# Placing every second pair's triangle in the other half for solve and apply, and moving a copy and the gate, in a hybrid RWKV-7 and attention layer

**Profiler page.** One profiled execution on the slowest core, in us unless ns is written; L12 is line 12 of the kernel. 1 busy time (PEld: TensorE's weight loads), 2 busy tenths in 40 slices (PEclk: granted clock), 3 DMA queues, 4 the chain that ended last, 5 costly groups with the idle time before them and its releaser, 6 DMA issues.

```text
span 1502.4 us, 37104 instructions
## 1 busy us (share of the span) xinstructions
PE 1450.3 (97%) x15784; PEld 1381.8 (92%) x15784; DVE 722.9 (48%) x1216; ACT 555.2 (37%) x1105; POOL 159.9 (11%) x172
## 2 busy tenths in 40 slices
PE   6999999889999999899899999999999999999998
PEld 5999999777888877799899999999999999999998
DVE  6214333657788775434554334543344433453335
ACT  7444121346666565533432232223322233222321
POOL 3000000223344341321100000000000000000000
PEclk9999999989999999999999999999999999999999
DMA  7121110000000012221221101101011011111003
GB/s 196 52 52 29 56 42 28 18 7 4 4 4 4 4 32 67 71 70 43 79 62 29 56 28 56 56 28 55 28 56 56 28 41 43 56 48 35 28 1 119
DMA packets 82201, 66.60 MB, mean 44 GB/s; under 512 B 14625, under 2 KB 74187, under 8 KB 82091
## 3 DMA queue, kind: packets, MB, share of 16 engines
q1 hardware_dynamic: 80187, 64.39, 14.4%
q10 hardware_dynamic: 1840, 0.53, 0.2%
q0 software_dynamic: 64, 0.03, 0.0%
HBM read 59.55 MB, written 5.44 MB: 43 GB/s over the span
## 4 chain that ended last, share of the span: by engine, by line
PE 50%; DVE 0%; ACT 0%; issue 0%
PE bank L116 17%; PE bank L118 17%; PE bank L117 17%; PE bank L2526 1%; DVE xn L2235 0%; ACT upper L2242 0%; DVE proj L2454 0%; DVE a_low L2248 0%; PE bank L2213 0%; ACT proj L2223 0%; DVE hT L2443 0%; ACT proj L2225 0%; DVE r_low L2248 0%
## 5 line engine op out<-in xcount | busy, mean ns | idle before, releaser
L116 PE MATMUL bank<-upper,w_first 128*128 128x384 f32 (+1 forms) x840 | 275.6, 328 | 4.3 <-DVE a_low L2248 2.9
L118 PE MATMUL bank<-upper,w_first 128*128 128x384 f32 (+1 forms) x840 | 274.0, 326 | 0.0
L2443 DVE TENSOR_TENSOR hT<-hT,bank 128x384 f32<-128x384 f32 (+1 forms) x384 | 198.2, 529 | 122.1 <-PE bank L118 119.7
L116 PE MATMUL bank<-u_hi,dw_hi 128*128 128x384 f32 (+1 forms) x768 | 250.7, 326 | 0.0
L118 PE MATMUL bank<-u_hi,dw_lo 128*128 128x384 f32 (+1 forms) x768 | 250.4, 326 | 0.0
L117 PE MATMUL bank<-u_lo,dw_hi 128*128 128x384 f32 (+1 forms) x768 | 250.3, 326 | 0.0
L2436 DVE TENSOR_TENSOR u_lo<-xn,u_hi 128x320 fp32r<-128x320 f32 (+1 forms) x96 | 51.5, 536 | 293.2 <-ACT u_hi L2398 293.2
L116 PEld LDWEIGHTS bank<-upper,w_first 128*128 128x128 f32 x840 | 157.7, 188 | 5.6 <-DVE a_low L2248 3.2
L118 PEld LDWEIGHTS bank<-upper,w_first 128*128 128x128 f32 x840 | 157.7, 188 | 0.0
L2380 ACT ACTIVATE dw_hi<-proj 128x1024 fp32r<-128x1024 f32 x32 | 32.2, 1053 | 303.3 <-PE bank L118 302.6
L116 PEld LDWEIGHTS bank<-u_hi,dw_hi 128*128 128x128 f32 x768 | 144.2, 188 | 0.0
(11 more groups left out here) (341 smaller groups left out, 2549.0 us busy)
## 6 DMA issues: line engine op xcount, KB each, us to landing
w_stage<-in_w_up SPq DMA_DIRECT2D x32, 512.0 KB, 4.5
proj<-in_w_down SPq DMA_DIRECT2D x32, 512.0 KB, 3.9
proj<-in_x SPq DMA_DIRECT2D x18, 512.0 KB, 5.2
w_stage<-in_w_in SPq DMA_DIRECT2D x16, 512.0 KB, 3.7
w_stage<-in_w_in SPq DMA_DIRECT2D x8, 256.0 KB, 4.2
out_y_prompt<-w_stage SPq DMA_DIRECT2D x4, 512.0 KB, 2.9
w_stage<-in_w_out SPq DMA_DIRECT2D x6, 256.0 KB, 2.9
w_stage<-in_w_out SPq DMA_DIRECT2D x12, 128.0 KB, 3.3
```

What stands on the lines that cost most here:

```text
L116: pe.matmul(out, hi, x_hi, start=first, stop=False)
L118: return pe.matmul(out, lo, x_hi, start=False, stop=last)
L2443: dve.tensor_tensor(hT[:, m, c:c + n], hT[:, m, c:c + n], bank[dn_bank(b, j)][:, 0:n], ALU.add).then_inc(dn_add.sem, 1)
```

**Timings so far.**

| what | value |
|---|---|
| median of 3 runs | 1507.22 us (1506.02 to 1513.04) |
| the profiled execution: its time, its span | 1504.19 us, 1502.4 us |
| granted clock of TensorE, mean | 0.991 |
| TensorE busy, TensorE weight loads | 1450.3 us (97%), 1381.8 us (92%) |
| VectorE busy | 722.9 us (48%) |
| ScalarE busy | 555.2 us (37%) |
| GpSimd busy | 159.9 us (11%) |
| apply's products, first and last start | 321.4 us and 587.7 us |

**Reference program.**

```python
def wkv_step(S, inp):
    r_t, w_t, k_t, v_t, a_t, b_t = inp
    sa = jnp.einsum('bhij,bhj->bhi', S, a_t)
    S = S * w_t[:, :, None, :] + sa[..., None] * b_t[:, :, None, :] + v_t[..., None] * k_t[:, :, None, :]
    return S, jnp.einsum('bhij,bhj->bhi', S, r_t)

# in rwkv7_time_mix: a_t is -kk, b_t is kk * a; the bonus, the norm of y and the gate follow
S_fin, y = lax.scan(wkv_step, wkv0, (rh, wh, kh, vh, -kk, kk * ah))
y = ((y - mean) * lax.rsqrt(var + LNX_EPS)) * lnx_w + lnx_b
out = (y + bonus) * g
```

**Change tried.** In `solve` and `apply` the even pairs of heads keep chunk `e` in half `e`, and the odd pairs work with the other half: `pairs` writes the odd pairs' first triangle in the other half of the partitions (two products in place of one), `turn_keys` turns their keys there (two half-wide products in place of a transpose), and the result of solve comes out there; apply brings it back. The order of the products goes over even and odd pairs in turn, so that the four quarters follow each other. The bank of `z` becomes two, `z0` and `z1`, and so does its copy. On ScalarE `applied` goes ahead of `turned_hats`; on TensorE `out_gate` goes ahead of `read_inner`.

```diff
--- before.py
+++ after.py
@@ -779,7 +779,7 @@
 
 SCHEDULE = [("zw*", 7), ("za*", 6), ("kk*", 7), ("p1", 5), ("cen^", 3), ("t1", 6), ("pt1^", 1), ("pm1^", 4), ("p2", 5), ("s0a", 2), ("s0b", 7), ("vt", 0),
             ("t2", 6), ("o1^", 4), ("p3", 5), ("kk'", 1), ("asq", 1), ("t3", 6), ("tr_v", 2), ("tr_a", 7), ("p4", 5),
-            ("var^", 1), ("t4", 6), ("bon", 4), ("p5", 5), ("z", 2), ("t5", 6), ("tr_b", 7), ("tr_k", 1), ("s1a", 0), ("s1b", 5),
+            ("var^", 1), ("t4", 6), ("bon", 4), ("p5", 5), ("z0", 2), ("z1", 0), ("t5", 6), ("tr_b", 7), ("tr_k", 1), ("s1a", 0), ("s1b", 5),
             ("wu0", 2), ("wu1", 6), ("pt0", 4), ("pm0", 7), ("q0", 1), ("q1", 3), ("gate^", 5), ("tg0", 0), ("tg1", 2), ("o0", 6),
             ("ab0'", 7), ("ab1'", 4), ("st0", 0), ("ak0'", 6), ("ak1'", 5), ("y0", 1), ("zw''", 7), ("za''", 4), ("st1", 2), ("y1", 3)]
 
@@ -870,6 +870,10 @@
 
         return ap.rearrange("p (x t) -> p x t", x=2)
 
+    def of_pairs(tile, odd):
+
+        return tile[:].rearrange("p (a b c) d -> p b a c d", a=2, b=2)[:, odd]
+
     def attends(j, e):
         return j + e > 0
 
@@ -935,6 +939,18 @@
                     mm = pe.transpose(out(name)[:, P * p:P * p + P], src[:, p], ident[:])
                 mm.then_inc(full(name), 1)
 
+            def turn_keys(j):
+                pe.wait_ge(f.read_of("tr_a"), f.before("tr_a", j))
+                A = ARs[j % 2][:, :, 0:P]
+                for p in range(4):
+                    to = out("tr_a")[:, P * p:P * p + P]
+                    if p % 2:
+                        for e in range(2):
+                            mm = pe.matmul(to[chunk[1 - e]], A[:, p, chunk[e]], ident[:], start=True, stop=True)
+                    else:
+                        mm = pe.transpose(to, A[:, p], ident[:])
+                mm.then_inc(full("tr_a"), 1)
+
             def turn_hats(j):
                 pe.wait_ge(bh_ok.sem, bh_ok.n(j))
                 turn(j, "tr_b", bh[:])
@@ -949,13 +965,14 @@
                     for e in range(2):
                         for hp in range(2):
                             rows = chunk[hp]
-                            mm = pe.matmul(both(out(f"{part}{hp}'")[chunk[e], P * p:P * p + P]), lhs[rows, p, chunk[e]],
-                                           both(ARs[j % 2][rows, p])[:, :, chunk[e]], start=True, stop=True)
+                            to, keys, queries = out(f"{part}{hp}'"), lhs[rows, p, chunk[e]], both(ARs[j % 2][rows, p])[:, :, chunk[e]]
+                            if part == "ab" and p % 2:
+                                pe.matmul(to[chunk[1 - e], P * p:P * p + 64], keys, queries[:, 0], start=True, stop=True)
+                                mm = pe.matmul(to[chunk[e], P * p + 64:P * p + P], keys, queries[:, 1], start=True, stop=True)
+                            else:
+                                mm = pe.matmul(both(to[chunk[e], P * p:P * p + P]), keys, queries, start=True, stop=True)
                             if p == 3 and e == 1:
                                 mm.then_inc(full(f"{part}{hp}'"), 1)
-
-            def heads(g):
-                return enumerate(range(g, 8, 2))
 
             def level_p(j, l):
 
@@ -1066,23 +1083,31 @@
 
                 pe.wait_ge(f.read_of("ak1'"), f.nth("ak1'", j - 1))
                 pe.wait_ge(f.read_of("tr_v"), f.nth("tr_v", j))
-                pe.wait_ge(f.read_of("z"), f.before("z", j))
-                for h in range(8):
-                    for e in range(2):
-                        mm = pe.matmul(out("z")[chunk[e], 64 * h:64 * h + 64], Ak[chunk[e], 0, h], vtok[chunk[e], 64 * h:64 * h + 64],
-                                       start=True, stop=True)
-                mm.then_inc(full("z"), 1)
+                for odd in range(2):
+                    pe.wait_ge(f.read_of(f"z{odd}"), f.before(f"z{odd}", j))
+                for n in range(4):
+                    for odd in range(2):
+                        h = 4 * (n // 2) + 2 * odd + n % 2
+                        for e in range(2):
+                            mm = pe.matmul(out(f"z{odd}")[chunk[e ^ odd], 64 * n:64 * n + 64], Ak[chunk[e], 0, h],
+                                           vtok[chunk[e], 64 * h:64 * h + 64], start=True, stop=True)
+                        if n == 3:
+                            mm.then_inc(full(f"z{odd}"), 1)
 
             def apply(j):
                 pe.wait_ge(f.read_of("tr_a"), f.nth("tr_a", j))
-                pe.wait_ge(f.read_of("z"), f.nth("z", j))
+                for odd in range(2):
+                    pe.wait_ge(f.read_of(f"z{odd}"), f.nth(f"z{odd}", j))
+                    pe.wait_ge(f.read_of(f"wu{odd}"), f.before(f"wu{odd}", j))
                 pe.wait_ge(f.read_of("t5"), f.nth("t5", j))
-                for g in range(2):
-                    pe.wait_ge(f.read_of(f"wu{g}"), f.before(f"wu{g}", j))
-                    for n, h in heads(g):
+                for n in range(4):
+                    for odd in range(2):
+                        h = 4 * (n // 2) + 2 * odd + n % 2
                         for e in range(2):
-                            mm = pe.matmul(out(f"wu{g}")[chunk[e], P * n:P * n + P], XT[chunk[e], h], AZ[chunk[e], h], start=True, stop=True)
-                    mm.then_inc(full(f"wu{g}"), 1)
+                            mm = pe.matmul(out(f"wu{odd}")[chunk[e], P * n:P * n + P], XT[chunk[e ^ odd], h], AZ[chunk[e ^ odd], h],
+                                           start=True, stop=True)
+                        if n == 3:
+                            mm.then_inc(full(f"wu{odd}"), 1)
 
             def read_inner(j):
 
@@ -1202,7 +1227,7 @@
                     pe.sem_inc(full("asq"), 1)
                 level_t(j, 3)
                 turn(j, "tr_v", v_in(j))
-                turn(j, "tr_a", ARs[j % 2][:, :, 0:P])
+                turn_keys(j)
                 level_p(j, 4)
                 if not first:
                     out_var(j - 1, j)
@@ -1215,9 +1240,9 @@
                 scores(j, 1)
                 apply(j)
                 turn_probs(j, 0)
-                read_inner(j)
                 if not first:
                     out_gate(j - 1, j)
+                read_inner(j)
                 transfers(j)
                 attend(j, 0)
                 if not last:
@@ -1430,13 +1455,16 @@
                 act.activation(yq[:], yq[:], ACT.Exp, scale=-0.5).then_inc(yrs.sem, 1)
 
             def solved(j):
-                act.wait_ge(f.full_of("z"), f.nth("z", j))
-                act.activation(AZ[:, :, 64:P], h4(out("z")[:]), ACT.Copy).then_inc(read("z"), 1)
+                for odd in range(2):
+                    act.wait_ge(f.full_of(f"z{odd}"), f.nth(f"z{odd}", j))
+                    act.activation(of_pairs(AZ, odd)[:, :, :, 64:P], out(f"z{odd}")[:, 0:256].rearrange("p (a c d) -> p a c d", a=2, c=2),
+                                   ACT.Copy).then_inc(read(f"z{odd}"), 1)
 
             def applied(j):
-                for g in range(2):
-                    act.wait_ge(f.full_of(f"wu{g}"), f.nth(f"wu{g}", j))
-                    act.activation(WU[:, group[g]], q4(out(f"wu{g}")[:]), ACT.Copy).then_inc(read(f"wu{g}"), 1)
+                for odd in range(2):
+                    act.wait_ge(f.full_of(f"wu{odd}"), f.nth(f"wu{odd}", j))
+                    act.activation(of_pairs(WU, odd), out(f"wu{odd}")[:].rearrange("p (a c d) -> p a c d", a=2, c=2),
+                                   ACT.Copy).then_inc(read(f"wu{odd}"), 1)
 
             def y_out(j):
                 if j > 0:
@@ -1488,8 +1516,8 @@
                     prep_exp(j + 1)
                 else:
                     outp.weights_upper(act, 1)
+                applied(j)
                 turned_hats(j)
-                applied(j)
                 probs_turned(j, 0)
                 probs(j, 1)
                 attended(j, 0)
```

**After the run.** New time over old: 1.0089, so slower.

The changed kernel takes 1521.35 us (median of 5 runs, 1517.93 to 1523.31), the kernel before 1507.22 us (1504.72 to 1513.04). The ratio is 1.0089, with a 95% interval from 1.0066 to 1.0113: it became slower by 0.9%, where 0.6% faster was forecast.

The account below looks back on a forecast made before the run. TensorE was taken to bound the head stage; a net 1.0 to 1.15 us per tile over nine tiles, less 0.1 to 0.2 per tile for VectorE, gave 8.7 us saved: 1498.5 us, between 1494.5 and 1503.5.

Parts of the forecast that it names:

- What solve and apply save: Head stage, each tile: using all four quarters makes solve 0.48 us and apply 0.96 us, 0.60 and 0.90 us less.
- TensorE sets the pace: Head stage: TensorE runs without a gap through solve, hats' turns, scores and apply, busy 2.00 of 2.00 us.
- The copy's move and the gate fill that wait: Before read: with apply's copy ahead of the hats', the gate fills the time read would wait for ScalarE; no size given.
- The gate only changes place: Head stage: the gate's product is merely moved and no added time is counted for it.
- The keys' turn: Key transposes: two of four become four half-wide products of two records, 0.26 to 0.4 us more per tile.
- The pairs: Split half of the pairs: the same columns stream in more records, about 0.05 us more.
- VectorE as the rival: Head stage: VectorE's masks and sums become the limit, TensorE waits, 0.3 us per tile remain, 1504.5 us; no separate chance.

**Why the prediction was wrong.**

The main cause: neither part of the change gains anything, since what the quarters save on TensorE (1.2 us per tile) is lost in waits for ScalarE's copies and for the program itself, and in a dearer turn of the keys. The quarters alone took 1515.95 us and the two moves alone 1516.34 us, against 1508.01 us for the kernel before; both together took 1521.35 against 1507.22 us, an outcome to which the prediction gave a chance of 0.05. The largest single piece that a run isolates is the move of apply's copy ahead of the hats' copies (the hats are two sets of keys that TensorE turns and ScalarE copies, `btok` and `ktok`): with it alone undone the changed kernel fell by 8.8 us, to 1512.51 us.

- **What solve and apply save: right.** The prediction took 0.60 us off solve and 0.90 us off apply in each tile, from the pace of a stage that uses all four quarters. In one tile solve went from 1.08 to 0.62 us and apply from 1.86 to 0.98 us, 1.34 us together. The median stretch from the bonus to the end of apply shrank by 1.16 us only, since in some tiles TensorE waits 0.2 to 0.3 us for its program in solve or right behind it; with 128 instructions added ahead of the tiles, so that its program came in at other places, the stretch shrank by 1.33 us.
- **TensorE sets the pace: wrong, and the step that failed first.** The prediction read this from TensorE's busy time, 2.00 of 2.00 us. Where it mattered TensorE had no lead over ScalarE: apply's second copy on ScalarE ended at 452.13 us, and read_inner, which needs it, started at 452.18 us, its weight loads having waited for that copy 3.0 us over the nine tiles. ScalarE's exponential and four copies stood in one queue ahead of it, so a quicker apply had nothing to gain there. With the quarters alone read_inner waited 8.0 us for ScalarE over nine tiles, and probabilities, gate and read_inner took 4.26 us in place of 3.40.
- **The copy's move and the gate fill that wait: wrong, and the step that cost most.** The prediction put apply's copy first and let the gate cover the rest. It did not look up whose banks the next products fill: the small transpose of the probabilities takes over the first hat's bank and read_inner the second hat's. All four copies had to end before read_inner in either order, and now TensorE waited 1.08 us ahead of the gate, in each of eight tiles, 8.6 us in all. Undoing this move alone gave 8.8 us back.
- **The gate only changes place: wrong.** Behind read_inner its 8 slow records kept the 96 quick records of read_inner from the 96 of transfers. Without it TensorE stood for want of instructions inside transfers, 0.7 to 1.4 us in each tile, 9.0 us in all. Putting the gate back alone (1522.14 us) took this down to 3.4 us and gained nothing: read_inner then waited 5.5 us for the second hat's copy, against 2.4 us in the changed kernel, and probabilities, gate and read_inner took 5.07 us per tile in place of 4.31. That the stall belongs to the place in the program, which comes to TensorE in blocks of 256 instructions, and not to the products is shown by shifting the program by half a block: transfers to attend fell from 2.68 to 1.53 us with no product of the tile changed. A tile fell from 34.02 to 33.45 us only, as 5.0 us of stalls came up in another stage of quick products; the launch as a whole took longer, 1527.14 us, since the shifting products themselves delayed the tiles by 10 us.
- **The keys' turn: right in kind, wrong in size.** That two of the keys' four transposes become four half-wide products was estimated at 0.26 to 0.4 us more per tile; it measured about 0.67: four turns took 0.53 us before (440.84 to 441.37) and take 1.20 us now (483.41 to 484.61). The two whole transposes suffer too, 0.20 and 0.26 us where they took 0.13 between others of their kind. The lines of the changed kernel:

```profile
483.41 0.27 PE L951 MATMUL bank<-ident,AR 128*128 128x128 f32 x1
483.61 0.44 PE L949 MATMUL bank<-ident,AR 128*64 128x128 f32 x4
483.98 0.33 PE L951 MATMUL bank<-ident,AR 128*128 128x128 f32 x1
484.24 0.44 PE L949 MATMUL bank<-ident,AR 128*64 128x128 f32 x4
484.61 0.48 PE L992 MATMUL bank<-Xs,Ad 64*64 64x32 f32 x10
```

- **The pairs: too low.** 0.05 us was counted for the split half of the pairs' products; attend, pairs and state together took 0.33 us more with the quarters alone and 0.53 us more in the changed kernel. A part of that is again waiting for instructions (1.5 us in three tiles of the changed kernel); the rest was not taken apart.
- **VectorE as the rival: not what happened.** The prediction's way to no gain was that TensorE would wait for VectorE's masks and sums. TensorE's largest wait for VectorE came to 7.8 us in three tiles in both kernels; the new waits for another engine were for ScalarE.

Summed for one tile of the changed kernel: 1.16 us saved up to apply; 0.91 us lost at the hat's copy, 1.10 us in transfers, 0.53 us from attend to the state, 0.66 us in the turns, and 0.22 us gained in the levels, net 1.83 us. What stays open is how much of the loss a better order of the copies or of the banks could turn into a gain; the best order tried, the hats' copies first and the gate ahead, still took 1512.51 us.

**What to carry to other kernels.**

Before an engine's work is shortened, look at the start of the next stage: if it needs what another engine finishes just then (here 0.05 us earlier), that engine may set the pace as well, however busy the first one looks. When two copies change places, look up for every later product which bank it takes over and whose copy frees it. And count instructions as well as columns: a stretch of very short products that runs without longer ones between can be limited by how fast the program comes in, and a slower product in the middle can take up that wait: the kernel before has the stall in transfers only in the one tile that has no gate there.

**What the runs showed of the hardware.**

The places of TensorE's stalls show that its program comes in blocks of 256 instructions, and that it can stop at their edges. Counting all of TensorE's instructions in order of start, the stalls in transfers of the changed kernel stand at instruction 4968, 7016, 9064, 11112, 13160, 15208, 17256, 19304 and 21352: the distances are multiples of 256. In the kernel before and in every experiment the gaps of over 0.6 us in the middle of a stage of the tiles that the profile puts down to issue lie on the same grid (the same remainder, 104, in each of the eight traces). A tile has 2009 instructions before and 2055 after; 2055 is 7 more than 8 blocks, so in the changed kernel the edge moves by only 7 a tile and stays inside transfers in all nine, while before it moves by 39 a tile. From the last edge ahead of such a stall to the first instruction behind it TensorE needed 2.8 to 3.5 us in the changed kernel: in the tile whose read_inner starts at 462.59 us the edge comes 0.35 us behind that start, the next one 1.89 us later, and the program goes on 3.2 us after the first. In the whole head stage no block took less than 2.7 us in the changed kernel and 2.8 us in the kernel before.

The Trainium skill, page "Runtime: NRT & Kernel Launch", section "Instruction fetch mechanics", says that an engine's instructions are refilled in blocks of 16 KiB, 256 instructions, while the current block runs, and that crossing an edge is mostly hidden. The traces agree on the block (93 packets of 16 KB; stalls at multiples of 256) but not on the hiding: the edge inside transfers, 1.9 us of products behind the one before it, cost 0.7 to 1.4 us in each tile of the changed kernel.

A float32 product with a moving part of only 16 columns was no cheaper than one of 128. In the products that were added to shift the program, 63 records took 11.39 us: the first 22 came 0.11 us apart at a granted clock of 1.00 (2.4 GHz), the later ones 0.21 us apart at 0.50 (1.2 GHz). In the same kernel without them the records of 128 columns with the same weights' shape (64 rows, 128 columns) came 0.11 us apart as well (292.30, 292.41, 292.52 us), at 1.00. In solve, whose records go over the four quarters in turn, a record of 64 columns held the engine 0.02 us. What keeps the records of 16 columns apart was not tried.
